# A dense expert pass: tiles split one tile ahead instead of two, and a sixth place for loads

## The diff under test

Tiles are split one tile ahead and the high parts have two places. The 2048 columns that were the third place become place 7 of the ring, used from tile 24 of the pass; its first load waits until tile 16 has been used. Once all places are open the ring has six (0, 1, 2, 5, 6, 7) where it had five. The buffer `inner_new` stays at the same address.

```diff
 SPLIT_TILES = [t for t, (kind, g, j) in enumerate(TILES) if kind == "V" or g >= AHEAD]
-SPLIT_AHEAD = 2
-HI_TILES = 3
+SPLIT_AHEAD = 1
+HI_TILES = 2
...
 PLACE_FROM = {3: (OLD, -2), 4: (OLD, -1), 5: (3 * GROUP + 4, 3 * GROUP + 3),
-              6: (TILES.index(("V", 2, GROUP - 1)) + 1, TILES.index(("V", 2, GROUP - 1)))}
-PLACES = 7
+              6: (TILES.index(("V", 2, GROUP - 1)) + 1, TILES.index(("V", 2, GROUP - 1))), 7: (3 * GROUP, OLD)}
+PLACES = 8
...
-        ring_of += [ws[:, :], S[:, (BLOCKS + 2) * D:(BLOCKS + 3) * D]]
+        ring_of += [ws[:, :], S[:, (BLOCKS + 2) * D:(BLOCKS + 3) * D], S[:, q0 + 2 * D:q0 + 3 * D]]
...
-        inner_new = [S[:, q0 + HI_TILES * D:q0 + HI_TILES * D + 512], g_in[:, :, :].rearrange("p a t -> p (a t)")]
+        inner_new = [S[:, q0 + 3 * D:q0 + 3 * D + 512], g_in[:, :, :].rearrange("p a t -> p (a t)")]
...
                 elif slot == 5:
                     sp.wait_ge(poly, 2 * AHEAD * PAIRS_G)
+                elif slot == 7:
+                    sp.wait_ge(ring_used, 2 * RING_PER_SPAN + OLD + 1)
```

More of the change, by code:

```diff
@@ L456, in hymba @@
         ring_of = [ring[:, i, :] for i in range(RING)] + [h2[:, i, :] for i in range(2)]
-        ring_of += [ws[:, :], S[:, (BLOCKS + 2) * D:(BLOCKS + 3) * D]]
+        ring_of += [ws[:, :], S[:, (BLOCKS + 2) * D:(BLOCKS + 3) * D], S[:, q0 + 2 * D:q0 + 3 * D]]
         ring_r_of = [ring_r[:, i, :] for i in range(RING)] + [h2_r[:, i, :] for i in range(2)]
-        ring_r_of += [ws_r[:, :], S_r[:, (BLOCKS + 2) * D:(BLOCKS + 3) * D]]
+        ring_r_of += [ws_r[:, :], S_r[:, (BLOCKS + 2) * D:(BLOCKS + 3) * D], S_r[:, q0 + 2 * D:q0 + 3 * D]]
         act_g = [S[:, (BLOCKS + i) * D:(BLOCKS + i + 1) * D] for i in range(3)]
         inner_old = [w2a2[:, i * 512:(i + 1) * 512] for i in range(2)]
-        inner_new = [S[:, q0 + HI_TILES * D:q0 + HI_TILES * D + 512], g_in[:, :, :].rearrange("p a t -> p (a t)")]
+        inner_new = [S[:, q0 + 3 * D:q0 + 3 * D + 512], g_in[:, :, :].rearrange("p a t -> p (a t)")]
         def act_at(g):
```

## The program it belongs to

```python
def block(args):                       # 128 tokens at a time
    xt, it, gt = args
    u = jnp.take(u_tab, it, axis=0)
    act = jax.nn.gelu(jnp.einsum('pd,pkd->pk', xt, u)) * gt
    vv = jnp.take(v_tab, it, axis=0)
    return jnp.einsum('pk,pkd->pd', act, vv)
```

## Where the time went without the edit

| | |
|---|---|
| median of the timed runs | 3558.7 us |
| the profiled execution, its own time | 3556.33 us |
| its span in the trace | 3554.5 us |
| TensorE, VectorE, ScalarE busy over the span | 93%, 81%, 29% |
| stretch 2400 to 3400 us, inside the dense pass: TensorE busy | 962.13 us |
| same stretch: VectorE busy | 923.78 us |
| same stretch: ScalarE busy | 413.69 us |
| same stretch: share of the DMA engines, data rate | 0.98, 387 GB/s |
| waits of ScalarE's high-part copies (L1329) for loads into the ring, 2180 to 3538 us | 95.7 us (V tiles), 64.0 us (U tiles) |

### Its profile

One profiled execution on the slowest core, in us unless ns is written; L12 is line 12 of the kernel. 1 busy time (PEld: TensorE's weight loads), 2 busy tenths in 40 slices (PEclk: granted clock), 3 DMA queues, 4 the chain that ended last, 5 costly groups with the idle time before them and its releaser, 6 DMA issues.

```text
span 3554.5 us, 56410 instructions
## 1 busy us (share of the span) xinstructions
PE 3304.1 (93%) x24502; PEld 2868.6 (81%) x24502; DVE 2863.3 (81%) x3400; ACT 1038.2 (29%) x1127; POOL 983.3 (28%) x516
## 2 busy tenths in 40 slices
PE   8999999899889996688999889999999999999998
PEld 6889987788778886644888877888888888888887
DVE  3885645499899769966699877888998989999998
ACT  2552223111122001100000443434344444444443
POOL 0000000012411332223122003344444445454452
PEclk9999999999989999898999999999999999999999
DMA  3442225588888997689788668899999999999996
GB/s 136 143 143 89 86 79 201 196 336 310 304 322 339 400 408 253 235 314 389 282 330 334 229 242 309 347 386 384 381 389 384 378 378 386 389 393 393 397 403 265
DMA packets 177271, 1071.93 MB, mean 302 GB/s; under 512 B 16256, under 2 KB 49152, under 8 KB 49408
## 3 DMA queue, kind: packets, MB, share of 16 engines
q0 software_dynamic: 73728, 536.90, 38.8%
q1 hardware_dynamic: 100992, 514.64, 37.9%
q10 hardware_dynamic: 2304, 16.78, 1.1%
HBM read 1047.29 MB, written 20.97 MB: 301 GB/s over the span
## 4 chain that ended last, share of the span: by engine, by line
PE 45%; DVE 35%; DMA 9%; issue 7%; ACT 3%; POOL 1%; DVEq 0%; SPq 0%; ACTq 0%
PE bank L712 11%; DVE acc L1394 8%; DVE gath L1388 7%; PE bank L748 4%; PE bank L973 4%; DMA gath<-in_peer_u,pick_i 3%; PE bank L1010 3%; PE bank L1012 3%; PE bank L1011 3%; PE bank L708 2%; PE bank L709 2%; PE bank L710 2%; DVE ring_r L1839 2%; PE bank L982 2%; PE bank L984 2%
## 5 line engine op out<-in xcount | busy, mean ns | idle before, releaser
L1926 POOL DMA_INDIRECT gath<-in_peer_v,pick_i x256 | 643.1, 2512 | 886.9 <-DVE acc L1394 788.5
L712 PE MATMUL bank<-hT,ring 128*128 128x256 f32 (+1 forms) x3680 | 811.8, 381 | 6.3 <-ACT hT L1115 3.0
L1926 POOL DMA_INDIRECT gath<-in_peer_u,pick_i x256 | 340.0, 1328 | 1622.9 <-DVE dots L1388 886.7
L712 PEld LDWEIGHTS bank<-hT,ring 128*128 128x128 f32 x3680 | 696.0, 190 | 111.7 <-ACT hT L1115 3.2
L1388 DVE CUSTOM_DVE_ANT_0 gath<-gath,h 128x2048 f32<-128x2048 f32 x256 | 583.2, 2291 | 82.7 <-DMA gath<-in_peer_u,pick_i 77.2
L1394 DVE SCALAR_TENSOR_TENSOR acc<-gath,gates,acc 128x2048 f32<-128x2048 f32 x256 | 600.6, 2346 | 7.7 <-DMA gath<-in_peer_v,pick_i 4.7
L982 PE MATMUL bank<-h_r,S_r 128*128 128x256 f32 x1664 | 473.0, 284 | 36.2 <-DVE S L1879 17.6
L983 PE MATMUL bank<-hT_r,S_r 128*128 128x256 f32 x1664 | 469.5, 282 | 0.0
L1010 PE MATMUL bank<-S_r,yT_r 128*128 128x512 f32 x1024 | 402.4, 393 | 26.5 <-DVE ring_r L1839 12.6
L1012 PE MATMUL bank<-S_r 128*128 128x512 f32 x1024 | 400.2, 391 | 0.0
L1329 ACT ACTIVATE S_r<-ring 128x2048 fp32r<-128x2048 f32 x142 | 270.4, 1911 | 286.3 <-PE bank L1012 103.2
(11 more groups left out here) (317 smaller groups left out, 5358.5 us busy)
## 6 DMA issues: line engine op xcount, KB each, us to landing
ring<-in_w_in SPq DMA_DIRECT2D x96, 1024.0 KB, 4.9
ring<-in_peer_uT SPq DMA_DIRECT2D x84, 1024.0 KB, 9.8
ring<-in_peer_v SPq DMA_DIRECT2D x78, 1024.0 KB, 8.2
ring<-in_wq SPq DMA_DIRECT2D x64, 1024.0 KB, 6.1
ring<-in_w_out SPq DMA_DIRECT2D x32, 1024.0 KB, 6.3
ws<-in_peer_v SPq DMA_DIRECT2D x24, 1024.0 KB, 8.1
ws<-in_peer_uT SPq DMA_DIRECT2D x22, 1024.0 KB, 10.9
S<-in_peer_v SPq DMA_DIRECT2D x22, 1024.0 KB, 7.5
```

The source lines that it names most:

```text
L712: mm = pe.matmul(banks[i % 4][:, 0:n], ring[:, slot, k * P:(k + 1) * P], rhs(k), start=(k == 0), stop=(k == KT - 1))
L1926: pool.indirect_dma_start(gath[:, slot, :], None, A[("peer_u", "peer_v")[table]], bass.IndirectOffsetOnAxis(ap=pick_i[:, b, k:k + 1], axis ...
```

## A guess before measuring

TensorE in the dense pass, fed by loads (DMA engines 98% busy) and VectorE (92%), would wait for low parts needed one tile sooner: net 8 us in each of 13 U segments, 105 us, giving 3660 us, range 3610 to 3710.

## Timing with the edit

Run time went up by 4.8%.

The changed kernel takes 3723.16 us (median of four runs, 3721.44 to 3727.72), against 3558.37 us for the kernel before, run beside it. The ratio is 1.0475, 95% interval 1.0454 to 1.0495: 165 us slower. The forecast was 3660 us, range 3610 to 3710.

What follows compares the result with a forecast made beforehand.

Steps and rivals of the forecast that it cites:

- the gates: VectorE's gates in a U segment: 2.2 us a segment on top of the waits after odd tiles.
- The chain: VectorE after an odd U tile: next split lands 7.6 us after its end, TensorE wants it after 5.67, waits 1.9.
- The idle time: TensorE's waits in the dense pass: net 8 us more in each of 13 U segments, 105 us.
- A second row: VectorE's gathered rows in a U segment: one doubled row perhaps, 2.3 us on top.
- The activations' split: VectorE's split of the activations: 2.4 us a U segment on top of the waits after odd tiles.
- what idle stretches absorb: Deduction from a U segment's summed waits, leaving about 12 us against some 4 lost before per U and V pair.
- one more tile of prefetch: Loads in the dense pass: up to 5.67 us against late loads, recovering only part of some 45 us idle.

## Afterwards

### Why the prediction was right in its direction and wrong in its size

- **Main cause.** The time rose from 3558.4 to 3723.2 us (ratio 1.0475) because the low part of the next tile now stands in VectorE's order behind the work of the odd U tile that has just ended: two combinations on what ScalarE copied out, the gates in the second tile of a segment, and a gathered row. TensorE waits for that low part, 111.0 us more idle time in the pass, and part of the tiles after such waits run at half clock, 51.4 us more. The forecast was 3660 us, 3610 to 3710. With the distance of the split set from 2 to 1 and nothing else changed, the kernel took 1.041 of the time before. With the distance set back to 2 in the changed kernel it took 1.0193.
- **The chain was right.** The prediction added copies, combinations, row and split to 7.6 us from the end of an odd tile against 5.67 us for the tile that runs meanwhile, so 1.9 us of waiting, and 2.2 us more where the gates are. The changed kernel waits 2.1 us at the sixth and eighth tile of most U segments and 4.3 us at the fourth. With the row taken ahead of the combinations, the 4.3 us became 2.0 and the kernel took 1.0245.
- **The idle time came out right, in part because terms offset each other.** The forecast was 8 us more in each of 13 U segments, 105 us, and TensorE's idle time in the pass rose by 111.0 us (54.3 to 165.3). The waits behind the four odd tiles with the gates, 9.9 us in the sum, are 11.0 us in the mean (4.48, 1.66 and 2.56 us at the fourth, sixth and eighth U tile, 2.3 at the second V tile). A second row in some segments is part of that. The activations' split, put at 2.4 us, came to a wait of 0.42 us at the fifth tile: VectorE catches up while TensorE works through the fourth at half clock. The terms add up to 14.6 us; the forecast took it down to about 12 for what idle stretches absorb, an allowance without a row behind it, and 165.3 us over 13 pairs of segments is 12.7.
- **The step that failed: the sum held waits alone, and priced TensorE's tile at 5.67 us throughout.** Tiles after the waits ran at half clock: after the 4.3 us wait at 2933.9 us the granted clock was 0.50 for 6.2 us, and the tile took 8.8 us. Over the pass 136 us were at half clock instead of 23, the same 8064 matmuls took 1362.3 us instead of 1310.9, 51.4 us more, and 111.0 + 51.4 is the 162.4 us by which the pass grew. The term was missing; 3660 and 51 us are 3711, so without it the upper end of 3710 was too low. The Trainium skill describes in "TensorE: Matmul & The Clock Gate", section "HAM oscillation — how this bites in real kernels", a matmul kernel in which a DMA wait ahead of every group of matmuls made each group start at the lower clock. This trace agrees for the fourth tile: all 13 of its waits (4.3 us, one 6.8) were followed by half clock, and it took 7.58 us in the mean against 5.70 before.
- **Is the clock a cost of its own?** Yes, in part. With throwaway matmuls put into the waits of the changed kernel, half-clock time fell from 136 to 51 us and the kernel from 1.0475 to 1.0425 of the time before, although TensorE did some 86 us more work. The real matmuls gained 33 us, while the pass became 22.9 us shorter. The other 10 went into idle and throwaway time, as VectorE's queue then holds the fifth tile up (1.51 us instead of 0.42).
- **The sixth place.** The prediction let one more tile of prefetch recover part of the idle time, inside its net, and put that idle time at 45 us or so where the pass has 54.3. At distance 1 it recovers nothing that shows: with that place left out the changed kernel took 1.0481, with it 1.0475, and the intervals overlap. Before, ScalarE's copies of high parts waited 95.7 us for loads of V tiles into the ring. In the changed kernel no wait of ScalarE for a load is left in the pass, and with five places 12.3 us are. The slower pass asks for less (338 GB/s instead of 378).
- **The places for high parts.** The forecast gave them no term of their own. At distance 1 having two and not three costs 0.7% (1.041 to 1.0481, with five places of the ring in both). The waits are nearly the same, and half-clock time is 149 us instead of 98, because more of the 2.1 us waits at the sixth and eighth tile are followed by half clock: 12 of 20, against 1 of 19. Why that is stays open. At distance 2, two places for high parts and six of the ring leave the kernel at 1.0193; what share of that either has wasn't measured.

### What to carry to other kernels

A buffer that looks idle may be what lets an in-order engine work out of step: count the lead in the order of each engine's queue, and ask what stands there ahead of the next operand once the lead is one tile less. Short waits of TensorE that recur in each period may have to be priced twice, as the wait and as the tile after it at half clock: here 111 and 51 us. A deeper prefetch was worth nothing here, where a new, shorter lead elsewhere already slowed the consumer.

### What the runs showed that was not expected

More work on TensorE made the kernel faster: 728 throwaway matmuls in the waits, 18 us less. Half clock also came after short waits: with a wait of 2.08 us at 2952.6 us the next 3.2 us ran at 0.50, as these stretches of the changed kernel show. Of its 19 waits of 2.1 us at the sixth and eighth U tile 9 were followed by half clock, and the other 10 left the tile at 5.8 us.

```profile
2954.70:2957.90 3.20, 3.19 (x15) 3.19 (x16) 3.20 (x2) 0.00 (x0) 1.48 (x2) 0.50 0.96 371
2957.90:2962.10 4.20, 4.20 (x36) 4.20 (x36) 1.22 (x1) 0.00 (x0) 2.03 (x1) 0.98 0.83 267
```

ScalarE, 28% busy, was on the chain as well: it makes the high part behind the odd tile's tanh, which held the low part up by 1.11 us once VectorE took its row ahead of the combinations.
